# Routing gates of the expert layer as one float32r product per token, the low parts of the weights on GpSimd, and an add of two halves on VectorE

### What does this kernel compute?

```python
def peer_ffn(x, wq, sub_keys, u, v):
    ...
        top_s, pos = lax.top_k(cand, PEER_TOPK)
        eidx = jnp.take_along_axis(cidx, pos, axis=-1)
        g = jax.nn.softmax(top_s, axis=-1)
        u_sel = jnp.take(u, eidx, axis=0)
        a = jax.nn.gelu(jnp.einsum('chkd,cd->chk', u_sel, xc, preferred_element_type=jnp.float32), approximate=False)
        w = (g * a).astype(x.dtype)
        v_sel = jnp.take(v, eidx, axis=0)
        return jnp.einsum('chk,chkd->cd', w, v_sel)
```

### What was edited?

A token's gates are split into a high and a remainder part (`gparts`). The row one-hot is now without the gate, for four tokens in one compare. The column one-hot is made twice side by side, once times the high and once times the remainder, so that one float32r matmul of 256 columns gives both halves of the token's table. ScalarE copies the remainder half out of PSUM to `gains0`, and VectorE adds it to the high half in PSUM and writes the table, with the four tokens innermost. GpSimd makes all four low parts of every pair in the gate stretch. Groups of four tokens are spread 3, 2, 3, 2 over the pairs to the end. Small buffers move into `sel` and `selT`. In the diff the moves of buffers and semaphore names that change nothing else are left out.

```diff
--- before.py
+++ after.py
@@ -75,6 +75,7 @@
         wl = sb("wl", [P, 4, QW], F32R)
         xh = sb("xh", [P, KB, S], F32R)
         xl = sb("xl", [P, KB, S], F32R)
+        gains0_at = nc.sbuf_base
         gains0 = sb("gains0", [P, 2, D])
         gains1 = region(4352, 2, D)
         gains2 = region(10240, 1, D)
...
@@ -107,24 +106,29 @@
         scr = region(29696, 4, NK)
         s16 = region(30208, PH, 4 * TOPK)
         i16 = region(30720, PH, 4 * TOPK)
-        s16c = sb("s16c", [P, 4, TOPK])
-        i16c = sb("i16c", [P, 4, TOPK], U32)
-        qsc = sb("qsc", [P, 2 * HD + 8])
+        sel_at = nc.sbuf_base
+        sel = sb("sel", [P, 4, TT, PH * TOPK])
+        selT_at = nc.sbuf_base
+        selT = sb("selT", [P, 4, S])
+        few = sel[:, 3, :, :].rearrange("p t k -> p (t k)")
+        t16 = few[:, 0:32]
+        p16 = few[:, 32:64].bitcast(U32)
+        pj = few[:, 64:128].rearrange("p (a k) -> p a k", a=2).bitcast(U32)
+        pf = few[:, 128:192].rearrange("p (a k) -> p a k", a=2)
+        gsm = few[:, 192:208]
+        ve2, rstd2 = few[:, 208:228], few[:, 228:248]
+        sinksc = few[:, 248:256]
+        s16c = selT[:, 3, 0:64].rearrange("p (a k) -> p a k", a=4)
+        i16c = selT[:, 3, 64:128].rearrange("p (a k) -> p a k", a=4).bitcast(U32)
+        qsc = selT[:, 3, 128:256]
 
         cand = peer_k[:, 0:2, :].rearrange("p t (i k) -> p t i k", i=1)[:, :, 0, :]
         candr = peer_k[:, 2:4, :].rearrange("p t (i k) -> p t i k", i=1)[:, :, 0, :]
         oneh = peer_k[:, 4:6, :].rearrange("p a b -> p (a b)").rearrange("p (a b) -> p a b", b=TOPK)
-        t16 = sb("t16", [P, TT * TOPK])
-        p16 = sb("p16", [P, TT * TOPK], U32)
-        pj = sb("pj", [P, 2, TT * TOPK], U32)
-        pf = sb("pf", [P, 2, TT * TOPK])
-        sel = sb("sel", [P, 3, TT, PH * TOPK])
-        selT = sb("selT", [P, 3, S])
-        gsm = sb("gsm", [P, TT * PH])
-
-
-        ohA = gains0[:, 0, :].rearrange("p (s n k) -> p s n k", s=2, n=4)
-        ohB = gains0[:, 1, :].rearrange("p (s n k) -> p s n k", s=2, n=4)
+
+        rowhot = nc.alloc_sbuf_tensor_at("rowhot", [P, 2, 4, P], F32R, offset=sel_at)
+        colhot = nc.alloc_sbuf_tensor_at("colhot", [P, 2, 4, 2, P], F32R, offset=gains0_at)
+        gparts = nc.alloc_sbuf_tensor_at("gparts", [P, 2, S], F32R, offset=selT_at + 2 * S * 4)
         stg = sb("stg", [P, 2, 2 * S])
         acts = nc.dram_tensor("acts", (DEPTH, NPAIR, P, 2 * S), F32, kind="Internal").ap()
         kvs = nc.dram_tensor("kvs", (DEPTH, N_KV, P, 2 * S), F32, kind="Internal").ap()
...
@@ -641,6 +645,10 @@
                         pool.sem_inc(parts_ready[2], 1)
                         pool.sem_inc(chunk_free[s], 1)
                 pool.sem_inc(pool_lows_done, 1)
+                pool.wait_ge(picks_ready, 1)
+                pool.sem_inc(picks_ready, -1)
+                low_rest(NPAIR - N_GATE, 4)
+                pool.sem_inc(pool_lows_done, 1)
                 pool.wait_ge(dve_lows_done, 1)
                 pool.sem_inc(dve_lows_done, -1)
                 powers_of_rows()
...
@@ -1113,8 +1121,8 @@
                     pe.wait_ge(slot_free[2 + s], 1)
                     pe.sem_inc(slot_free[2 + s], -1)
                     for n in range(4):
-                        last = pe.matmul(PS[:, 4 + 2 * s, n * P:(n + 1) * P], ohA[:, s, n, :], ohB[:, s, n, :],
-                                         start=True, stop=True)
+                        last = pe.matmul(ps2(2 + s)[:, 2 * n * P:2 * (n + 1) * P], rowhot[:, s, n, :],
+                                         colhot[:, s, n, :, :].rearrange("p i k -> p (i k)"), start=True, stop=True)
                     last.then_inc(act_full[2 + s], 1)
 
                 with pe.Fori(0, N_GATE - 1):
...
@@ -1129,8 +1137,10 @@
 
                 with pe.Fori(0, 6):
                     experts((0, 1, 0))
+                    experts((1, 0))
                     experts((1, 0, 1))
-                with pe.Fori(0, 14):
+                    experts((0, 1))
+                with pe.Fori(0, 2):
                     experts((0, 1))
 
                 for s in (2, 3):
...
@@ -1642,30 +1652,28 @@
                         act.sem_inc(slot_free[1], 1)
                         act.sem_inc(acts_kept[s] if kept else acts_out[s], 1)
 
-                def experts(c, s, first=False, kept=False, at=None, slots=()):
+                def experts(c, s, first=False, kept=False, slots=()):
 
                     high(s, 0)
                     expert(c - 1, 1 - s, 0, first)
                     high(s, 1)
                     if slots:
-                        gates_out(at, slots[0])
+                        gate_lows(slots[0])
                     high(s, 2)
                     if len(slots) > 2:
-                        gates_out(at + 4, slots[1])
+                        gate_lows(slots[1])
                     expert(c - 1, 1 - s, 1, kept=kept)
                     high(s, 3)
                     if slots:
-                        gates_out(at + 4 * len(slots) - 4, slots[-1])
-
-                av = arena[:, :].rearrange("p (e n) -> p n e", n=S)
-
-                def gates_out(at, s):
+                        gate_lows(slots[-1])
+
+                def gate_lows(s):
 
                     act.wait_ge(act_full[2 + s], 1)
                     act.sem_inc(act_full[2 + s], -1)
-                    act.sem_inc(oneh_used[s], 1)
-                    act.activation(av[:, bass.ds(at, 4), :], PS[:, 4 + 2 * s, :].rearrange("p (n e) -> p n e", n=4),
-                                   ACT.Copy).then_inc(slot_free[2 + s], 1)
+                    act.activation(gains0[:, s, 0:4 * P].rearrange("p (n e) -> p n e", n=4),
+                                   ps2(2 + s).rearrange("p (n i e) -> p n i e", n=4, i=2)[:, :, 1, :],
+                                   ACT.Copy).then_inc(lows_out[s], 1)
 
                 experts(1, 1, True)
                 experts(2, 0, True)
...
@@ -1678,17 +1686,12 @@
                 experts(N_ROUTE + 1, 1)
                 experts(N_ROUTE + 2, 0)
                 with act.Fori(0, 6) as i:
-                    for k in range(2):
-                        experts(2 * i + N_GATE + 1 + k, 1 - k, at=24 * i + 12 * k, slots=(k, 1 - k, k))
-                with act.Fori(0, 6) as i:
-                    for k in range(2):
-                        experts(2 * i + N_GATE + 13 + k, 1 - k, at=16 * i + 8 * k + 144, slots=(0, 1))
-                experts(NPAIR - 1, 1, kept=True, at=S - 16, slots=(0, 1))
+                    for k, (at, slots) in enumerate(((0, (0, 1, 0)), (12, (1, 0)), (20, (1, 0, 1)), (32, (0, 1)))):
+                        experts(4 * i + N_GATE + 1 + k, 1 - k % 2, slots=slots)
+                experts(NPAIR - 1, 1, kept=True, slots=(0, 1))
                 for j in range(2):
                     expert(NPAIR - 1, 1, j, kept=True)
-                    gates_out(S - 8 + 4 * j, j)
-                act.drain().then_inc(gates_done, 1)
-                act.sem_inc(oneh_done, 1)
+                    gate_lows(j)
 
                 def cast(buf, j, first=False):
 
...
@@ -2490,50 +2493,53 @@
                 for t in range(TT):
                     dve.wait_ge(dve_full[2 + t], 1)
                     dve.sem_inc(dve_full[2 + t], -1)
-                    dve.tensor_copy(selT[:, :, t * P:(t + 1) * P],
-                                    ps2(2 + t)[:, 0:3 * P].rearrange("p (i n) -> p i n", i=3)
-                                    ).then_inc(slot_free[2 + t], 1)
+                    mine = slice(t * P, (t + 1) * P)
+                    dve.tensor_copy(selT[:, 0:2, mine], ps2(2 + t)[:, 0:2 * P].rearrange("p (i n) -> p i n", i=2))
+                    own(dve.tensor_copy(gparts[:, 0, mine], ps2(2 + t)[:, 2 * P:3 * P]))
+                    own(dve.tensor_tensor(gparts[:, 1, mine], ps2(2 + t)[:, 2 * P:3 * P],
+                                          gparts[:, 0, mine].bitcast(F32), SUB))
+                    dve.sem_inc(slot_free[2 + t], 1)
                 low(0, 3, 2)
-                own(dve.engine_nop())
+                dve.sem_inc(picks_ready, 1)
 
                 def onehots(at, s):
 
-                    dve.wait_ge(oneh_used[s], 1)
-                    dve.sem_inc(oneh_used[s], -1)
-                    dve.tensor_tensor(ohB[:, s, :, :], bc(iota[:, :].unsqueeze(1), 4, P),
-                                      bc(selT[:, 1, bass.ds(at, 4)].unsqueeze(2), 4, P), ALU.is_equal)
+                    own(dve.tensor_tensor(rowhot[:, s, :, :], bc(iota[:, :].unsqueeze(1), 4, P),
+                                          bc(selT[:, 0, bass.ds(at, 4)].unsqueeze(2), 4, P), ALU.is_equal))
                     for n in range(4):
-                        last = dve.tensor_scalar(ohA[:, s, n, :], iota[:, :], selT[:, 0, bass.ds(at + n, 1)],
-                                                 selT[:, 2, bass.ds(at + n, 1)], ALU.is_equal, MUL)
+                        last = dve.scalar_tensor_tensor(colhot[:, s, n, :, :], bc(iota[:, :].unsqueeze(1), 2, P),
```

(57 more changed lines are left out.)

### Where does the old version spend its time?

The page is one execution under the profiler, slowest core; times in us unless marked ns, Lnnn a source line. Parts: engine busy times, 40 slices in busy tenths (PEclk is TensorE's granted clock), DMA queues, the critical chain, the costliest instruction groups (busy, mean ns, idle before and its releaser), DMA issues. The chain is left out here.

```text
span 2506.7 us, 57329 instructions
## 1 busy us (share of the span) xinstructions
PE 2415.1 (96%) x16509; PEld 2210.5 (88%) x16509; DVE 1745.4 (70%) x3945; ACT 1343.7 (54%) x2396; POOL 710.7 (28%) x564
## 2 busy tenths in 40 slices
PE   7999999999999999999999999999999999899998
PEld 6889999999888888888999999988888887688996
DVE  5647777887777777564777788777777767556346
ACT  3545555676555555454455567665555543434443
POOL 5665444000000000566544400000000043134665
PEclk9999999999999999999999999999999999999999
DMA  6244566444566666623466644556666644432454
GB/s 242 89 145 167 211 230 225 164 155 171 186 236 245 238 243 237 244 85 138 166 217 223 229 164 152 182 175 247 234 247 236 243 161 155 144 135 105 176 189 151
DMA packets 98053, 475.31 MB, mean 190 GB/s; under 512 B 11808, under 2 KB 13344, under 8 KB 50720
## 3 DMA queue, kind: packets, MB, share of 16 engines
q1 hardware_dynamic: 97392, 472.91, 52.9%
q10 hardware_dynamic: 560, 1.19, 0.1%
HBM read 438.41 MB, written 35.65 MB: 189 GB/s over the span
## 5 line engine op out<-in xcount | busy, mean ns | idle before, releaser
L1414 ACT ACTIVATE wh<-ring 128x512 fp32r<-128x512 f32 x1428 | 882.1, 627 | 621.4 <-ACTq L1413 617.9
L2102 DVE TENSOR_TENSOR wl<-ring,wh 128x512 fp32r<-128x512 f32 x961 | 672.7, 705 | 275.0 <-DVEq L2101 257.2
L1099 PE MATMUL PS<-xh,wh 128*128 128x256 f32 x2048 | 593.9, 290 | 6.9 <-PEq L1095 5.4
L1099 PE MATMUL PS<-xl,wh 128*128 128x256 f32 x2048 | 579.9, 283 | 0.0
L1099 PE MATMUL PS<-xh,wl 128*128 128x256 f32 x2048 | 579.9, 283 | 0.0
L510 POOL TENSOR_TENSOR wl<-ring,wh 128x512 fp32r<-128x512 f32 x295 | 391.2, 1349 | 292.9 <-POOLq L509 289.4
L895 PE MATMUL PS<-wh,xh 128*128 128x512 f32 x1088 | 425.3, 391 | 2.2 <-PEq L892 2.2
L895 PE MATMUL PS<-wh,xl 128*128 128x512 f32 x1088 | 423.5, 389 | 0.0
L895 PE MATMUL PS<-wl,xh 128*128 128x512 f32 x1088 | 423.4, 389 | 0.0
L1099 PEld LDWEIGHTS PS<-xh,wh 128*128 128x128 f32 x2048 | 392.7, 192 | 12.8 <-issue 12.1
L1099 PEld LDWEIGHTS PS<-xl,wh 128*128 128x128 f32 x2048 | 393.3, 192 | 0.0
(11 more groups left out here) (339 smaller groups left out, 3817.4 us busy)
## 6 DMA issues: line engine op xcount, KB each, us to landing
ring<-in_peer_u SPq DMA_DIRECT2D x128, 1024.0 KB, 4.8
ring<-in_peer_v SPq DMA_DIRECT2D x128, 1024.0 KB, 4.8
acts<-stg SPq DMA_DIRECT2D x124, 256.0 KB, 2.1
gains<-acts SPq DMA_DIRECT2D x124, 256.0 KB, 4.9
ring<-in_w_in SPq DMA_DIRECT2D x24, 1024.0 KB, 4.9
ring<-in_w_gate_up SPq DMA_DIRECT2D x22, 1024.0 KB, 4.8
ring<-in_peer_wq SPq DMA_DIRECT2D x16, 1024.0 KB, 4.8
ring<-in_w_down SPq DMA_DIRECT2D x11, 1024.0 KB, 4.8
```

Of the source, the lines that this page charges most:

```text
L1099: last = pe.matmul(PS[:, 2 * j, 0:S], w[:, q, k * P:(k + 1) * P], x[:, at, :], start=at + i == 0, stop=at + i == 9)
L1414: act.activation(wh[:, q, :], ring[:, s, q * QW:(q + 1) * QW], ACT.Copy).then_inc(high_ready[q], 1)
L2102: part = dve.tensor_tensor(wl[:, q, :], ring[:, s, q * QW:(q + 1) * QW], wh[:, q, :].bitcast(F32), SUB)
```

### What were the times without the change?

| | before |
|---|---|
| median of 3 runs (all) | 2511.76 us (2506.16 to 2512.29) |
| profiled execution, span | 2506.7 us |
| TensorE busy | 2415.1 us, 96% |
| VectorE busy | 1745.4 us, 70% |
| ScalarE busy | 1343.7 us, 54% |
| GpSimd busy | 710.7 us, 28% |
| gate products, first and last start | 454.9 and 1660.4 us (two layers), 1024 records for 512 tokens |

### What was expected?

VectorE was to bound the gate stretch: 8.3 us of its own work plus 2.3 from GpSimd, 10.6 us a pair, 276 us a layer, 142 us more in all. 2512 + 142 gave 2650 us, rounded, range 2560 to 2715.

### What happened to the run time?

Slower: a run takes 7.5% more time than it did.

The changed kernel takes 2698.48 us (median of four runs, 2697.91 to 2700.37) against 2512.03 us for the kernel before (median of four): a ratio of 1.0746, 95% interval 1.0731 to 1.0762, slower by 186 us. The profiled execution spans 2695.8 us, 189.1 more than before.

A forecast was written before the change was run, and what follows sets the result against it.

The forecast's parts named there:

- TensorE is the limit before, and one record per token would bring it to 175 us: Gate stretch: TensorE busy 50.00 of 50 us, 26 pairs 205 us; with 58 records a pair, 6.7 us, TensorE alone 175 us.
- VectorE's own work exceeds TensorE's: Gate stretch: a four-token group costs VectorE 3.3 us, 8.3 us a pair of 2.5 groups, above TensorE's 6.7 us.
- the new addition: VectorE, each group: 512 elements, one input read from PSUM, priced like the 512-element compare at 0.69 us.
- The four column products: VectorE, each group: four fused products of 256 elements replace four of 128, at 0.28 us of pace, each lasting 0.42 us.
- The terms other than the addition: VectorE, each group: wide compare 0.69 us, a wait behind it of some 0.25 us, four fused products at 0.42 us each.
- GpSimd and VectorE take turns: Gate stretch: VectorE operations with two SBUF inputs don't advance beside GpSimd products; of GpSimd's 5.2 us a pair, 2.3 land on VectorE.
- 65 groups a layer: Gate stretch: the forecast counted 26 pairs of 2.5 four-token groups in each of two layers.
- The way to a faster kernel that was named: Gate stretch: engines interleave nearly for free, a group under 2.7 us, TensorE stays the limit; 2455 us, chance of faster 0.12.

### Why was the prediction right, and where its sizes were off?

**What was forecast and what came.** 2650 us, 2560 to 2715, was forecast and 2698 measured. The main cause of the 186 us is that VectorE became the limit of the gate stretch: it needs 4.66 us for a group of four tokens, 64 groups a layer, where the stretch of the kernel before took 205 us. 148 of the 186 us are the turns that VectorE and GpSimd take, one standing still for part of the time in which the other reads SBUF: with the row of indices that the one-hot operations compare with read from PSUM instead of SBUF, and nothing else changed, the kernel took 2550.4 us and a group 3.50 us. Of what is left, that kernel's trace (41 us longer than the one before) shows 30 in its two stretches (220 us each against 205), VectorE's own new work, and 11 around them.

**TensorE is the limit before, and one record per token would bring it to 175 us.** The first half holds: from 500 to 550 us TensorE was busy 50.00 us of 50. The second was never reached: in no kernel of this study with the new products did the stretch fall under 200 us, and VectorE's groups held it there, apart from small waits for ScalarE's copies in two of them.

**VectorE's own work exceeds TensorE's.** Forecast was 3.3 us a group, 3.5 was measured with the turns taken away. The term that was mis-sized is the new addition: priced like a 512-element compare at 0.69 us, it took 1.05. Its walk is the reason, as it took 0.68 us where all three sides were walked contiguously (which writes the table in an order that its readers don't take), and that kernel was 36 us faster than the one with the index row in PSUM. The four column products were priced at 1.68 us and took 1.66. The terms other than the addition came 0.17 us shorter together, since the operations start closer to each other than they last (0.97, 0.95 and 1.58 us from start to start).

**GpSimd and VectorE take turns.** The mechanism held; the size was too small. Of 5.2 us of GpSimd work a pair, 2.3 were laid on VectorE, an estimate with no sum behind it; 1.16 us a group, 2.9 a pair, were measured. With two GpSimd products beside them, four column products took 3.70 us instead of 1.67. VectorE then worked or waited for the turn nearly all of the time, with only 0.27 us of idle time a group, so what GpSimd's products took from it was not hidden. The Trainium skill, "SBUF — State Buffer", Who interferes with whom, has it that a VectorE instruction with two SBUF inputs contends with a GpSimd instruction that reads SBUF, and one with a single SBUF input outside the 2-port modes does not; the run with the row in PSUM agrees, its column products between 472 and 486 ns in all 512 cases.

**Not in the sum, and some luck in it.** The 12 us around the two stretches were not in the forecast. In the first layer 4.6 of them are plain in the timeline: the first wide compare starts 2.1 us later, and the first four column products, beside GpSimd, take 3.45 us where the four scaled one-hots took 1.11. In the stretches a group takes 3.50 + 1.16 = 4.66 us against 10.6 / 2.5 = 4.24 in the forecast, and over 63 steps in two layers that is 0.42 x 126 = 53 us more. Against that stand 17 us too many, as the forecast took 65 groups a layer (26 pairs of 2.5) where there are 63 steps. 53 + 12 - 17 = 48 us, what the forecast was short by. That a count too high took off a quarter of what two sizes too low and a term left out had missed is luck; with the right count the same prices give about 2636 us, still within the stated range.

**The way to a faster kernel that was named** (the two engines interleave for nearly nothing, a group costs under 2.7 us, 2455 us) failed on both conditions. Even without turns and with a contiguous addition a group cost 3.12 us or more, and the kernel took 2514.4 us.

**The moved low parts gave little.** Moved alone to GpSimd in the kernel before, they made it 26 us slower (2535.9 against 2510.1); put back on VectorE in the changed kernel, they made it 16 us slower (2714.1). So the idle GpSimd was not free help: beside its products VectorE's compare of two SBUF inputs went from 686 to 839 ns and its scaled one-hots from 339 to 669.

**TensorE's clock is a follower here.** In slices of 50 us from 500 to 750 us the granted clock was between 0.84 and 0.93, and 1.00 from 500 to 550 us in the kernel before. In the timeline the level is seen by the distance of records: TensorE had idled 3.28 us before the gate products at 603.62 us, and from 604.5 on its records are 0.21 us apart, at 600 and after 608 us 0.12: the level of 1.2 GHz there, and that of 2.4 GHz here.

```profile
599.94 0.28 PE L1107 MATMUL PS<-xl,wh 128*128 128x256 f32 x1
600.06 0.28 PE L1107 MATMUL PS<-xh,wl 128*128 128x256 f32 x1
603.62 0.70 PE L1124 MATMUL PS<-colhot,rowhot 128*128 128x256 f32 x4 [3.28 <-PEq L1122]
...
604.50 0.42 PE L1107 MATMUL PS<-xh,wl 128*128 128x256 f32 x1
604.72 0.41 PE L1107 MATMUL PS<-xh,wh 128*128 128x256 f32 x1
604.93 0.41 PE L1107 MATMUL PS<-xl,wh 128*128 128x256 f32 x1
...
608.04 0.28 PE L1107 MATMUL PS<-xl,wh 128*128 128x256 f32 x1
608.16 0.28 PE L1107 MATMUL PS<-xh,wl 128*128 128x256 f32 x1
```

The lower level cost no time, since VectorE waited for nobody in the same stretch.

### What carries over to other kernels?

Before work is given to an idle GpSimd, look at what VectorE does beside it: operations with two tensor inputs in SBUF pay for each GpSimd product, here 0.7 to 1.0 us of its 1.3, and so did float32 scalings with one. If one input can lie in PSUM (a constant row, an intermediate still there), the turns may vanish; here they did at the price of one copy of 0.3 us a layer. And when a change shortens the limiting engine, add up the next engine's work per unit first, with a strided operation priced by a row of the same walk and not by its element count.

### What was not expected of the hardware?

- The 512-element addition of PSUM and SBUF took 1.05 us with steps of 1024 bytes in PSUM, 512 bytes in SBUF and runs of four elements in its output, and 0.68 us with all three in runs of 128 or more. Which side costs was not separated. The Trainium skill, "Advanced Engine Details and Errata", Memory Cachelines, gives SBUF lines of 16 bytes, with a penalty where each access meets a different one, and PSUM lines of 8 bytes; reads with such steps are of that kind, and the measured 0.37 us agrees in direction.
- A float32 scaling of 128 elements with one tensor input in SBUF also took turns: 339 ns alone, 669 beside GpSimd's low parts. The Trainium skill, "SBUF — State Buffer", Who interferes with whom, counts `tensor_scalar` among the operations that may enter a 2-port mode and then contend with GpSimd. The contention agrees with the kernel before with its low parts moved to GpSimd, 669 ns; no row shows which mode the operation was in.
- A GpSimd product of 1.3 us kept VectorE from working for less than its own length: 0.7 us on average in the changed kernel (1.16 us a group over 52/32 products), 0.9 in the kernel with the low parts moved alone, 1.0 where two products meet four column products.
